# Modulation strips spread over other stages, the router matrix held stationary, and inverse roots tile by tile, in a two-block diffusion model with expert-choice layers

### What is the reference?

```python
def modulate(x, shift, scale):
    return rms_norm(x) * (1 + scale) + shift

def expert_choice_ffn(h, w_router, w_gate, w_up, w_down):
    b, n, d = h.shape
    cap = CAPACITY_FACTOR * n // N_EXPERTS
    aff = jax.nn.softmax((h @ w_router).astype(jnp.float32), axis=-1)
    gates, idx = lax.top_k(jnp.swapaxes(aff, 1, 2), cap)
    xs = jax.vmap(lambda hb, ib: hb[ib])(h, idx)
    a = jnp.einsum('becd,edf->becf', xs, w_gate)
    up = jnp.einsum('becd,edf->becf', xs, w_up)
    y = jnp.einsum('becf,efd->becd', jax.nn.silu(a) * up, w_down) * gates.astype(h.dtype)[..., None]
    return jax.vmap(lambda ib, yb: jnp.zeros((n, d), yb.dtype).at[ib.reshape(-1)].add(yb.reshape(-1, d)))(idx, y)

# in reference(), for i in (0, 1): m = 0 is the pool mixer, m = 1 the recurrence; 16 experts
        mod_l = (silu_c @ mod_w[i] + mod_b[i])[:, None, :]
        mod_c = (silu_cc @ mod_w[i] + mod_b[i])[None, None, :]
        sh1_l, sc1_l, g1_l, sh2_l, sc2_l, g2_l = jnp.split(mod_l, 6, axis=-1)
        ...
        x = x + g1_l * o_l
        x = x + g2_l * expert_choice_ffn(modulate(x, sh2_l, sc2_l), moe_router[i], moe_w_gate[i], moe_w_up[i], moe_w_down[i])
        ...
    return rms_norm(x, final_gain)
```

### What does the change do?

The strips are spread anew: 6 in the window stage, 4 in the pool stage, none in the router norm of block 0, 6 in its choice, 6 in the first norm of block 1 and 2 in the choice of block 1. The rows of part 5 (`g2`) are no longer broadcast in a stage of their own but inside the choice, where GpSimd makes the diagonal. In both router norms the router matrix becomes the stationary operand and the turned tile the moving one; the sums are then experts by tokens, are copied once and turned back. Where the inverse root is known (block 0), ScalarE makes both copies of the turned tile. Loads ahead of the router norm's stores are now issued behind them. In the window stage the root is taken for each tile, products and turns of the strips are interleaved with the window sums, and the decay constants of the recurrence are computed at the end of the stage and not at its beginning.

```diff
@@ -465,7 +472,10 @@
                     sp.dma_start(dst, src).then_inc(rest_landed if n else first_landed, 16)
                 for dst, src in extra:
                     sp.dma_start(dst, src).then_inc(extra_landed, 16)
-                if prefetch:
+                if beside:
+                    for j in range(beside.count):
+                        beside.load(sp, j)
+                if prefetch and not router:
                     prefetch(sp)
                 if router:
                     for e, stream in pairs(nc.sync, streams):
@@ -475,6 +485,8 @@
                             sp.dma_start(out[:, ds(e * 2 + (i - T_LAT * stream), 1), :], h[i][:].unsqueeze(1))\
                               .then_inc(stored[i], 16)
                         sp.dma_start(seed[stream][:, ds(e * 2 - T_LAT * stream, 2), :], x[:, ds(e * 2, 2), :]).then_inc(seeded, 16)
+                    if prefetch:
+                        prefetch(sp)
                     for i in range(2):
                         sp.wait_ge(stored[i], 16 * (tiles // 2))
                     sp.wait_ge(seeded, 16 * (tiles // 2))
@@ -507,6 +519,9 @@
                     if router:
                         wait(act, routed, e * 2 + (i - 1))
                         nc.scalar.activation(ht[i][:, 0:4, :], turned[2 * i][:], ACT.Copy).then_inc(out_lo, 1)
+                        if known:
+                            act.wait_ge(turned_hi, e * 2 + (i + 1))
+                            nc.scalar.activation(ht[i][:, 4:8, :], turned[2 * i + 1][:], ACT.Copy).then_inc(out_hi, 1)
                     elif split:
                         wait(act, split_lo, e * 2 + (i - 1))
                         modulated(whole[i][:, 0:4, :], turned[2 * i][:], stream, 0).then_inc(out_lo, 1)
@@ -524,14 +539,11 @@
                     if before:
                         copy_lo(*before)
                     if e * 2 + i in strip_of:
-                        j = strip_of[e * 2 + i]
-                        beside.copy_out(act, j)
-
-                        if j + 2 < len(beside.numbers):
-                            beside.load(act, j + 2)
-                        else:
-                            ahead.load(act, j + 2 - len(beside.numbers))
+                        beside.copy_out(act, strip_of[e * 2 + i])
                 copy_lo(*LAST)
+                if router:
+                    act.wait_ge(routed, tiles)
+                    nc.scalar.activation(by_expert[:], by_expert_sum[0:EXPERTS, 0:tiles * P], ACT.Copy).then_inc(by_expert_ready, 1)
 
             @blk.vector
             def _(dve):
@@ -566,6 +578,8 @@
                 def copy_hi(e, stream, i):
 
                     t = e * 2 + i
+                    if router and known:
+                        return
                     dve.wait_ge(turned_hi, e * 2 + (i + 1))
                     if router:
                         wait(dve, routed, e * 2 + (i - 1))
...
@@ -598,8 +613,8 @@
                     pe.wait_ge(out_lo, e * 2 + (i + 1))
                     pe.wait_ge(out_hi, e * 2 + (i + 1))
                     for k in range(KC):
-                        last = nc.tensor.matmul(logits[:, (e * 2 + i) * EXPERTS:(e * 2 + i + 1) * EXPERTS], ht[i][:, k, :],
-                                                w_router[:, k, :], start=k == 0, stop=k == KC - 1)
+                        last = nc.tensor.matmul(by_expert_sum[0:EXPERTS, ds((e * 2 + i) * P, P)], w_router[:, k, :],
+                                                ht[i][:, k, :], start=k == 0, stop=k == KC - 1)
                     last.then_inc(routed, 1)
 
                 if extra:
@@ -626,11 +641,16 @@
                     route(*LAST)
                 if tiles - 1 in strip_of:
                     beside.turn(pe, strip_of[tiles - 1])
-
-
-
-
-def choice_stage(core, name, block, logits, streams, beside=None, ring=None):
+                if router:
+                    pe.wait_ge(by_expert_ready, 1)
+                    for t in range(tiles):
+                        nc.tensor.transpose(logits[:, t * EXPERTS:(t + 1) * EXPERTS], by_expert[:, t * P:(t + 1) * P],
+                                            core.ident[0:EXPERTS, 0:EXPERTS])
+
+
+
+
+def choice_stage(core, name, block, logits, streams, beside, early, g2, ring=None):
 
...
@@ -689,6 +710,8 @@
                 chain(nc.vector.tensor_copy(pool_of[0][:], turned[0:48].rearrange("p k m -> p (k m)")))
 
                 for r in range(rounds):
+                    if r == rounds // 2:
+                        beside.finish(dve, 0)
                     left, rest = pool_of[r % 2], pool_of[1 - r % 2]
                     eight = best[:, 8 * r:8 * r + 8]
                     chain(nc.vector.max(eight, left[:]))
@@ -714,17 +737,29 @@
                 if streams == 2:
                     nc.vector.tensor_copy(core.gate_t[:, 32:48], lists[:, 0, 32:48]).then_inc(placed, 1)
                     nc.vector.tensor_copy(core.index_t[:, 32:48], lists[:, 1, 32:48]).then_inc(placed, 1)
-                if beside:
-                    for n in range(len(beside.parts)):
-                        beside.finish(dve, n)
+                dve.wait_ge(beside.turned, beside.count)
+                for n in range(1, len(beside.parts)):
+                    beside.finish(dve, n)
+
+            @blk.gpsimd
+            def _(pool):
+
+                beside.wait_ready(pool, 1)
+                for s in range(streams):
+                    wait(pool, spread_made, s)
+                    nc.gpsimd.tensor_tensor(diag[:], core.ident[:].unsqueeze(1).to_broadcast([P, KC, P]),
+                                            core.mod_col(block, 5, s).unsqueeze(2).to_broadcast([P, KC, P]), ALU.mult)\
+                      .then_inc(diag_made, 1)
 
             @blk.scalar
             def _(act):
                 act.wait_ge(step, 2)
                 nc.scalar.activation(aff[:], aff[:], ACT.Exp).then_inc(exps, 1)
-                if beside:
-                    for j in range(len(beside.numbers)):
-                        beside.copy_out(act, j)
+                for j in range(beside.count):
+                    beside.copy_out(act, j)
+                for s in range(streams):
+                    act.wait_ge(spread_made, s + 1)
+                    nc.scalar.activation(g2[:, s, :], spread[:].rearrange("p n m -> p (n m)"), ACT.Copy).then_inc(row_made, 1)
 
             @blk.tensor
             def _(pe):
@@ -732,10 +767,16 @@
                 for t in range(HALF):
                     last = nc.tensor.transpose(turned[0:48, t, :], wide[:, t, :], core.ident[:])
                 last.then_inc(turned_s, 1)
-                if beside:
-                    for j in range(len(beside.numbers)):
-                        beside.product(pe, j)
-                        beside.turn(pe, j)
+                for j in range(beside.count):
+                    beside.product(pe, j)
+                    beside.turn(pe, j, finished=1 if j == 2 else 0)
+                for s in range(streams):
+                    pe.wait_ge(diag_made, s + 1)
+                    wait(pe, row_made, s)
+                    for n in range(2):
+                        last = nc.tensor.matmul(spread[:, n, :], core.ones[:],
+                                                diag[:, 4 * n:4 * n + 4, :].rearrange("p k m -> p (k m)"), start=True, stop=True)
+                    last.then_inc(spread_made, 1)
                 pe.wait_ge(listed, 4)
                 for n, of in enumerate((values, places)):
                     for way in range(2):
...
@@ -1405,31 +1445,33 @@
                                                 stop=all(p[2] // BANK != at // BANK for p in pieces[i + 1:]))
                     last.then_inc(summed, 1)
 
-                def strip(j):
-                    mod.product(pe, j)
-                    mod.turn(pe, j, finished=j // 2)
-
 
                 pe.wait_ge(core.band_landed, 16)
                 for i, (kind, col) in enumerate(((0, REACH - 1), (2, REACH - 1 + P - REACH))):
                     last = nc.tensor.matmul(mod.col_bank[:, 128 + 32 * i:160 + 32 * i], core.ones[:],
                                             band[:, kind, :, col:col + REACH], start=True, stop=True)
                 last.then_inc(weights_summed, 1)
+                pe.wait_ge(ends_step, 1)
                 window_sums(0)
+                mod.product(pe, 0)
                 window_sums(1)
-                pe.wait_ge(ends_step, 1)
-                strip(0)
-                strip(1)
+                mod.turn(pe, 0)
+                mod.product(pe, 1)
+                mod.turn(pe, 1)
                 window_sums(2)
-                strip(2)
+                mod.product(pe, 2)
                 window_sums(3)
+                mod.turn(pe, 2, finished=1)
                 window_sums(4)
-                strip(3)
+                mod.product(pe, 3)
                 window_sums(5)
+                mod.turn(pe, 3, finished=1)
                 window_sums(6)
-                strip(4)
+                mod.product(pe, 4)
```

(96 more changed lines are left out.)

18 lines of the change are left out of this document (9 added, 9 removed).

### What did one profiled run look like?

How to read it: one execution, slowest core, us unless ns; L and a number is a source line. 1 busy time by engine, 2 the same in 40 slices (tenths; PEclk the granted TensorE clock), 3 DMA queues, 4 the chain that set the end, 5 groups by cost and what they waited for, 6 DMA issues and landing times. The chain is left out here.

```text
span 2352.5 us, 30954 instructions
## 1 busy us (share of the span) xinstructions
PE 2056.2 (87%) x11362; PEld 1727.1 (73%) x11362; DVE 1690.9 (72%) x1983; ACT 1249.6 (53%) x1255; POOL 296.0 (13%) x127
## 2 busy tenths in 40 slices
PE   5978699999999999999459999569829999999993
PEld 4656399998888999998347777457718888888882
DVE  2354788888877888888256777642588999999993
ACT  3221255555555555555257676520327777777772
POOL 0000012222222222220000101100000111011010
PEclk9986699999999999999669999879559999999997
DMA  8657978888887778886511112030359999999994
GB/s 303 214 190 273 353 232 264 273 271 265 262 263 252 256 255 263 272 272 203 152 30 36 45 50 94 9 152 1 146 197 374 390 385 407 396 391 392 405 353 161
DMA packets 253108, 558.77 MB, mean 238 GB/s; under 512 B 12063, under 2 KB 164855, under 8 KB 228471
## 3 DMA queue, kind: packets, MB, share of 16 engines
q1 hardware_dynamic: 236919, 507.62, 59.7%
q0 software_dynamic: 11904, 41.95, 6.8%
q10 hardware_dynamic: 4224, 8.39, 1.1%
HBM read 511.78 MB, written 46.14 MB: 237 GB/s over the span
## 5 line engine op out<-in xcount | busy, mean ns | idle before, releaser
L898 PE MATMUL moe_gu<-moe_x,moe_w_hi 128*128 128x320 f32 x2048 | 526.7, 343 | 0.9 <-DVE moe_x L996 0.9
L989 DVE TENSOR_TENSOR moe_w_lo<-raw,moe_w_hi 128x2048 fp32r<-128x2048 f32 x192 | 437.7, 2288 | 66.9 <-ACT moe_w_hi L943 66.9
L898 PE MATMUL moe_gu<-moe_x,moe_w_lo 128*128 128x160 f32 x2048 | 452.3, 241 | 0.0
L898 PEld LDWEIGHTS moe_gu<-moe_x,moe_w_lo 128*128 128x128 f32 x2048 | 380.1, 191 | 0.6
L898 PEld LDWEIGHTS moe_gu<-moe_x,moe_w_hi 128*128 128x128 f32 x2048 | 368.6, 189 | 2.5 <-DVE moe_x L996 1.1
L943 ACT ACTIVATE moe_w_hi<-raw 128x2048 fp32r<-128x2048 f32 x192 | 364.7, 1909 | 4.8 <-PEq L105 4.8
L1285 DVE TENSOR_TENSOR moe_w_lo<-raw,moe_w_hi 128x2048 fp32r<-128x2048 f32 x128 | 289.6, 2286 | 19.7 <-ACT moe_w_hi L1245 19.5
L1245 ACT ACTIVATE moe_w_hi<-raw 128x2048 fp32r<-128x2048 f32 x128 | 245.4, 1919 | 95.8 <-PEq L105 40.0
L916 PE MATMUL moe_y_sum<-moe_w_hi,moe_h 128*128 128x512 f32 x512 | 201.6, 394 | 0.0
L860 POOL DMA_INDIRECT x_lat<-moe_y,index_t x16 | 89.1, 5568 | 664.7 <-DVE moe_y_ctx L1030 664.7
L1285 DVE TENSOR_TENSOR moe_w_lo<-row_raw,moe_w_hi 128x2048 fp32r<-128x2048 f32 x64 | 146.4, 2290 | 27.3 <-ACT moe_w_hi L1245 27.2
(11 more groups left out here) (270 smaller groups left out, 4078.3 us busy)
## 6 DMA issues: line engine op xcount, KB each, us to landing
raw<-in_moe_w_up SPq DMA_DIRECT2D x126, 1024.0 KB, 7.3
raw<-in_moe_w_gate SPq DMA_DIRECT2D x98, 1024.0 KB, 6.9
raw<-in_moe_w_down SPq DMA_DIRECT2D x96, 1024.0 KB, 6.9
raw<-in_mod_w SPq DMA_DIRECT2D x40, 1024.0 KB, 7.0
row_raw<-in_moe_w_down SPq DMA_DIRECT2D x32, 1024.0 KB, 7.0
row_raw<-in_moe_w_gate SPq DMA_DIRECT2D x30, 1024.0 KB, 8.0
raw<-in_mod_w ACTq DMA_DIRECT2D x8, 1024.0 KB, 8.6
raw<-in_lru_w_in SPq DMA_DIRECT2D x8, 1024.0 KB, 9.5
```

What stands on the lines that cost most here:

```text
L898: last = nc.tensor.matmul(out[:, 0:cols * slots], w[at][:, col:col + P], x[:, k, 0:cols, :], start=k == 0 and n == 0, stop=k == KC - 1 and ...
L989: nc.vector.tensor_tensor(w_lo[s % PLACES][:], core.raw[(first + s) % RING][:], w_hi[s % PLACES][:].bitcast(F32), ALU.subtract).then_inc(c ...
```

### How long did it take before?

| quantity | value |
| --- | --- |
| median of the timed runs | 2348.54 us |
| profiled execution, its own time | 2354.11 us |
| its span in the profile | 2352.5 us |
| TensorE busy / VectorE busy / ScalarE busy | 87% / 72% / 53% of the span |
| GpSimd busy | 13% |
| granted TensorE clock, mean (1 is 2.4 GHz) | 0.916 |
| window stage, from the first load of `mod_w` to the first pool product | 6.50 to 80.44 us |
| pool stage | from 80.44 us |
| router norm of block 0, end of its last router product | 221.65 us |
| row broadcast of block 1, first work to last | 1645.36 to 1657.73 us |
| granted clock in 140-160, 160-180, 180-200, 200-260 us | 0.83, 0.78, 0.67, 0.64 |
| TensorE busy in the same stretches | 12.07 of 20, 17.85 of 20, 18.70 of 20, 49.02 of 60 us |

### Did it help?

Change in run time: -0.69%.

The changed kernel took 2338.54 us, the median of 8 runs (2332.49 to 2344.5). The kernel before took 2355.7 us over its 8 runs (2347.22 to 2362.4). The ratio is 0.9931, with a 95% interval of 0.9909 to 0.9953: faster by 0.7%. The span of the profiled execution went from 2352.5 to 2335.9 us, 16.6 us less. I split that difference by stage. A stage time is that of one execution, and the 8 executions of the kernel before lie up to 15.2 us apart, so a stage difference of a few us shows little by itself.

A forecast was written before the change was run, and what follows sets the result against it. TensorE was taken to set the pace in window and pool stages and to limit the router norms through its clock; stage terms summed to 27.5 us won, less 1 us in the second choice, giving 2322 us, range 2304 to 2338.

The forecast's parts named there:

- forecast +9 us: First norm of block 1: TensorE at half clock, 5 us per tile; six strips with 12 MB lose 9 us.
- forecast -19 and -5 us: Router norms: block 0 wins 22 us less 3 for added copy and turn; block 1 taken as 5 us won.
- no gain of its own in passes: Router product: pass count stays; 128 columns past a small weight should cost what loading 128 columns cost.
- a middle case for the clock: Router norms: block 0 likeliest 40 us, between 55 and 32; block 1 5 us won, between 10 won and 2 lost.
- step from 60 to 40 us: Router norm of block 0: lasts about 60 us, likeliest 40 us after the change, written as 22 us won.
- forecast +1.5 us: Window stage: 3.5 us and 2 us won, 7 us lost to the moved decay chain, net 1.5 us lost.
- 5.5 us won on TensorE: Window stage: 3.5 us won by roots tile by tile, 2 us by interleaving.
- forecast -6, -4 and -2 us: Pool stage wins 6 us from two strips fewer; two rows fewer to broadcast win 4 us, one in block 1 2 us.
- forecast -2 us: Choice of block 0: two strips fewer ahead of the turned lists, 2 us won.

### Why was the prediction wrong?

The direction was right and the size was not: a gain of 1.1% was forecast (2322 us, range 2304 to 2338), and the kernel took 2338.54 us, 0.7% less than the kernel before in the same runs. In us, 26.5 were forecast and 17.2 won. Of the 16.5 us between 2322 and 2338.54, 7.2 are the base: the forecast counted from 2348.54 us, the median of 3 runs, and over 8 runs the kernel before took 2355.7. The other 9 are steps that missed in opposite directions, one stage 25.5 us worse and two others 13.5 us better than forecast. That the total came so near is luck.

**The main cause: strips in the first norm of block 1 (forecast +9 us, measured +34.5 us).** The change put six modulation strips into this stage, and it grew from 59.2 to 93.7 us. The prediction saw TensorE busy for only 8.77 of 20 us there and priced the strips by free time on TensorE and by 12 MB of loads: "six strips with 12 MB behind the input stretch it: 9 us lost". That was the step that failed: it had the path wrong, and left out the wait of ScalarE for each strip. The stage was a ring of waits: squares and root on ScalarE, scaling on VectorE, transposes on TensorE. The new code closes this ring through the strip: ScalarE has to copy the strip's sums out before it may square the next tile, so transposes, turn, product and copy-out (1.97 + 1.71 + 3.59 + 0.60 us, the first three near half clock) stood in series in every strip tile, 10.05 us a tile in place of 4.77. With the copy-out moved behind the next tile's squares and nothing else changed, the stage took 66.8 us, 7.6 us more than before the change, and the kernel 2311.62 us, a ratio of 0.9811. So the 9 us forecast would have been about right in size for that order of instructions; it overlooked the order that the code has. TensorE's clock rose from 0.52 to 0.68 with the move, and the run does not part the two: at the durations of the faster case (1.09 + 0.95 + 1.90 us) the same ring would still take about 6.7 us, an estimate from those rows, so some 3.3 of the 5.28 us that each strip tile lost hang on the low clock. With the six strips left out, the stage took 59.3 us and the kernel 2300.37 us. With the strip loads cut to a sixteenth of their bytes the cadence stayed at 10.05 us and the stage took 90.4 us, so the loads did not set the pace. The Trainium skill, "TensorE: Matmul & The Clock Gate", section "Architectural detail: the array is 16× 32×32, not 1× 128×128", says that the queues of ScalarE and VectorE are strictly first in, first out; the trace agrees, since squares whose input had long landed stood behind a copy-out that waited 4.68 us.

**Router norms (forecast -19 and -5 us, measured -26.4 and -11.1 us).** The prediction gave the operand swap no gain of its own in passes, which held: 128 passes before and after. It took a middle case for the clock, and this term was too small. (Its step from 60 to 40 us is 20 us and not the 22 it wrote.) With the swap the granted clock was 0.91 and 0.85 where it had been 0.68 and 0.51, and the time from tile to tile fell: in block 0 to 2.87 us, still set by TensorE (transposes 1.09 us, product 1.92 us), and in block 1 from 5.0 to 3.25 us at the end of the stage, there set by VectorE's work. Not the passes but the clock brought this: 16 passes of the old form took 3.43 us at a fallen clock and 1.96 us at a high one, and 16 of the new form 1.92 us. With the router product put back to the old operands the clocks were 0.54 and 0.52, the stages 54.4 and 46.1 us, and the kernel took 2370.01 us, ratio 1.0061. The swap alone is worth 16.0 + 11.5 = 27.5 us in the two stages; without it the whole change loses time. The stage of block 0 was also longer to begin with, 64.8 us and not the 60 us assumed.

**Window stage (forecast +1.5 us, measured +2.3 us).** Right as to the mechanism. The forecast was 5.5 us won on TensorE and 7 us lost to the chain that computes the recurrence's decay constants. The sums of the first column block ended at 26.0 us where they had ended at 30.6, the first modulation part was ready 3.3 us earlier, and the last strip's turn ended at 74.3 us where it had ended at 78.4, 4.1 us won. But the decay chain ran behind the last strip, from 74.85 us to 80.68 us, and the stage's end waited for it: 6.4 us lost.

**Pool stage and row broadcasts (forecast -6, -4 and -2 us, measured -4.1, -3.0 and -3.2 us).** Two strips at 1.90 + 1.05 us took 5.4 us off TensorE's busy time in the pool stage; 1.3 us came back as idle time.

**Choice of block 0 (forecast -2 us, measured +1.8 us).** The prediction counted strips (two fewer ahead of the turned lists) and overlooked two new waits. The third strip's turn waits until VectorE has finished the first part, which the code does only in the middle of its sixteen rounds; and the two `g2` rows stand on TensorE ahead of the turn of the lists, one behind the other. The timeline of the changed kernel shows both, and that VectorE, done with its rounds at 230.95 us, then waited 8.81 us:

```profile
213.92 1.84 PE L287 MATMUL mod_cols<-pick,mod_row 128*128 128x2 f32 x8 [6.99 <-DVE mod L302]
...
230.16 3.76 PE L777 MATMUL choice_spread<-choice_diag,ones 128*128 128x512 f32 x4
...
235.96 3.38 PE L777 MATMUL choice_spread<-choice_diag,ones 128*128 128x512 f32 x4 [2.04 <-POOL choice_diag L750]
...
239.76 0.36 DVE L728 COPY choice_lists<-choice_out 128x192 f32<-128x192 f32 x1 [8.81 <-PE choice_out L783]
```

In the kernel before VectorE waited there as well, 7.00 us, behind eight strips. The 1.8 us by which its wait grew are the 1.8 us of the stage. This is read from the traces alone; no run took either wait away.

**The recurrence (no change forecast, measured -4.7 us) stays open.** Its code did not change. It took 323.3 us before and 318.2 to 321.8 us in the changed kernel and its four variants, 319.3 us without strips ahead of it, so the strips are not the cause. TensorE's busy time for the same 1248 instructions went along, 269.37 us at a granted clock of 0.91 before and 264.01 us at 0.93 after; what raised the clock, and whether more than the scatter of single executions is in it, no run shows.

### What carries over to other kernels?

Free time on an engine does not say that work fits in for nothing: where a stage is a ring of waits across engines, ask in whose instruction order each new wait stands, and place it behind the work that the next round needs first. Here one copy per strip, moved by one tile, was worth 26.9 us. Where a product has a thin operand, compare both operand orders by the granted clock of the stretch and not by passes; here that was worth 27.5 us in two short stages. When several parts are changed at once, measure the stages apart: a gain of 51 us and a loss of 34.5 us looked like a small gain.

### What did the runs show of the hardware that was not expected?

TensorE's busy share in the profile did not go with its clock. In the router norm of block 1 it was busy for 40.63 of 46.10 us with the turned tile stationary, at a granted clock of 0.52, close to the lower of the two levels, 1.2 GHz. With the router matrix stationary it was busy for 26.99 of 34.60 us, at 0.85, mostly the upper level, 2.4 GHz. The first of these kernels is the changed one with the old operands of the router product. Work takes longer at the lower clock (the old 16 passes 3.43 us and not 1.96), which raises the busy share by itself, but the difference stays where the shares are nearly the same. The second part of this stage in the changed kernel ran at 1.00, busy for 20.00 of 22.40 us:

```profile
1665.90:1688.30 22.40, 20.00 (x170) 16.07 (x168) 15.59 (x20) 9.98 (x20) 0.00 (x0) 1.00 0.79 297
```

In the kernel before, 40 us of the same stage ran at 0.50, busy for 36.82 us. The Trainium skill, "TensorE: Matmul & The Clock Gate", section "What's actually happening", says that the engine is throttled by default and that activity releases the throttle; by the busy share alone one would have expected no slow case here, and the measurement decides.

The clock also rose with the order of instructions: in the first norm of block 1 it was 0.52 with the ring of waits and 0.68 with the copy-out moved one tile later, with the same TensorE instructions, and a strip's product fell from 3.59 to 1.90 us. The order of one ScalarE instruction so paid twice.
